# The projections of a second transformer block: tokens stationary, weights 512 wide, three fp32r passes

**Trace summary.** The page is one execution under the profiler, slowest core; times in us unless marked ns, Lnnn a source line. Parts: engine busy times, 40 slices in busy tenths (PEclk is TensorE's granted clock), DMA queues, the critical chain, the costliest instruction groups (busy, mean ns, idle before and its releaser), DMA issues.

```text
span 463.7 us, 7321 instructions; the slowest of 8 cores (458.8 to 463.7 us)
## 1 busy us (share of the span) xinstructions
PE 453.8 (98%) x2862; PEld 395.9 (85%) x2862; DVE 219.8 (47%) x413; ACT 228.7 (49%) x413; POOL 193.4 (42%) x118
## 2 busy tenths in 40 slices
PE   8899999999999999999999999999999999999997
PEld 7688887887788779778998989999999998878775
DVE  2797553545544566565646453333333221525322
ACT  3781672624325745796326755434444742335600
POOL 0006041322425005687723949988888820012300
PEclk9899999999999999999999999999999999999999
DMA  7980462222022023213643646656565699961001
GB/s 171 259 264 1 139 214 103 90 92 90 1 90 92 1 91 98 90 47 62 211 137 106 212 153 184 188 182 190 182 189 180 188 303 342 338 222 64 0 2 45
DMA packets 22970, 65.13 MB, mean 140 GB/s; under 512 B 3100, under 2 KB 8092, under 8 KB 22936
## 3 DMA queue, kind: packets, MB, share of 16 engines
q1 hardware_dynamic: 22392, 64.40, 43.6%
q10 hardware_dynamic: 544, 0.26, 0.2%
HBM read 62.04 MB, written 0.52 MB: 135 GB/s over the span
## 4 chain that ended last, share of the span: by engine, by line
PE 89%; DVE 3%; DMA 3%; ACT 2%; issue 1%; SPq 0%; DVEq 0%
PE ps L1774 15%; PE ps L1775 14%; PE ps L1776 14%; PE ps L2260 9%; PE ps L2148 9%; PE ps L1802 3%; PE ps L1981 3%; PE ps L2007 3%; PE ps L1832 3%; PE ps L1818 3%; DMA xin<-in_x 2%; PE ps L2245 1%; PE ps L2329 1%; PE ps L1853 1%; PE ps L1957 1%
## 5 line engine op out<-in xcount | busy, mean ns | idle before, releaser
L492 POOL TENSOR_TENSOR weights_a<-weights_in_a,weights_a 128x1024 fp32r<-128x1024 f32 x46 | 109.7, 2397 | 106.5 <-ACT weights_a L640 106.4
L1775 PE MATMUL ps<-xl,weights_a 128*128 128x258 f32 (+3 forms) x376 | 111.6, 297 | 0.0
L1775 PEld LDWEIGHTS ps<-xl,weights_a 128*128 128x128 f32 x376 | 71.1, 189 | 1.5
L1774 PE MATMUL ps<-xh,weights_a 128*128 128x258 f32 (+3 forms) x216 | 68.7, 318 | 0.0
L1776 PE MATMUL ps<-xh,weights_a 128*128 128x258 f32 (+3 forms) x216 | 66.3, 307 | 0.0
L640 ACT ACTIVATE weights_a<-weights_in_a 128x1024 fp32r<-128x1024 f32 x46 | 48.3, 1055 | 28.5 <-DMA weights_in_a<-in_w 28.5
L1774 PE MATMUL ps<-xl,weights_a 128*128 128x258 f32 (+1 forms) x176 | 49.9, 283 | 0.9 <-DVE xl L1570 0.9
L1776 PE MATMUL ps<-xl,weights_a 128*128 128x258 f32 (+1 forms) x176 | 49.5, 281 | 0.0
L1174 DVE TENSOR_TENSOR split_a<-ps,split_a 128x512 fp32r<-128x512 f32 (+1 forms) x32 | 21.0, 655 | 56.3 <-ACT split_a L659 56.3
L1774 PEld LDWEIGHTS ps<-xh,weights_a 128*128 128x128 f32 x216 | 40.7, 188 | 7.1 <-issue 5.6
L1776 PEld LDWEIGHTS ps<-xh,weights_a 128*128 128x128 f32 x216 | 40.6, 188 | 2.1
(11 more groups left out here) (290 smaller groups left out, 965.9 us busy)
## 6 DMA issues: line engine op xcount, KB each, us to landing
weights_in_a<-in_w SPq DMA_DIRECT2D x70, 512.0 KB, 4.5
weights_in_b<-in_w SPq DMA_DIRECT2D x20, 512.0 KB, 4.9
weights_in_c<-in_w SPq DMA_DIRECT2D x8, 512.0 KB, 8.8
xin<-in_x SPq DMA_DIRECT2D x5, 512.0 KB, 12.8
vback<-vtok SPq DMA_DIRECT2D x4, 448.0 KB, 3.4
xin<-in_x SPq DMA_DIRECT2D x3, 384.0 KB, 10.9
weights_in_a<-in_w SPq DMA_DIRECT2D x3, 384.0 KB, 10.4
xs<-in_x SPq DMA_DIRECT2D x1, 1032.0 KB, 10.1
```

Source lines behind the costliest of these rows:

```text
L492: pool.tensor_tensor(wlo[s][:, :, :], wraw[s][:, :, :], whf[s][:, :, :], ALU.subtract).then_inc(sig(f"w_lo{s}"), 1)
L1774: pe.matmul(dst, whi[s][:, k, :], a, start=(n == 0), stop=False)
L1775: pe.matmul(dst, whi[s][:, k, :], z, start=False, stop=False)
```

**Timings so far.**

- time, median of 3 runs: 464.21 us (463.88 to 465.75)
- span of the profiled execution (slowest core, 7): 463.7 us; the cores 458.8 to 463.7
- TensorE busy in the span: 453.8 us (98%)
- VectorE, ScalarE, GpSimd busy: 219.8, 228.7, 193.4 us
- granted TensorE clock, mean of core 7: 0.996
- start of the first projection of the changed part: 382.4 us
- busy between 390 and 450 us: TensorE 59.6 us, ScalarE 24.8 us, VectorE 24.3 us, GpSimd 7.6 us

**Reference program.**

```python
def shared_kv(x, ln_g, w_kv, k_norm_g, cos, sin):
    h = rmsnorm_2(x, ln_g)
    k, v = jnp.split(h @ w_kv, 2, axis=-1)              # 1024 -> 256 + 256, 4 heads of 64
    ...
    k = partial_rope(rmsnorm_2(k, k_norm_g), cos, sin)  # norm over 64, rotation of the first 16
    ...

def swa_sink_mixer(x, ln_g, w_in, q_norm_g, sinks, w_out, k_band, v_band, cos, sin):
    h = rmsnorm_2(x, ln_g)
    q, z = jnp.split(h @ w_in, 2, axis=-1)              # 1024 -> 1024 + 1024, 16 heads of 64
    q = partial_rope(rmsnorm_2(q, q_norm_g), cos, sin)
    ...
        # a block of 128 queries sees its own and the previous block of keys, window 128
        m = jnp.maximum(jnp.max(s, axis=-1, keepdims=True), sink)
        p = jnp.exp(s - m)
        denom = jnp.sum(p, axis=-1, keepdims=True) + jnp.exp(sink - m)
        o = jnp.einsum("bkgqc,bckd->bqkgd", p / denom, vb.astype(jnp.float32))
    ...
    return (o * jax.nn.silu(z)) @ w_out                 # 1024 -> 1024
```

**Change tried.** In the last layer, the weights of four blocks (512 output features) form a quad of four pieces, each with 256 input features, 512 KB like a block, fetched in runs of 1 KB. Each piece is split into fp32r halves in the slots of the other weights: ScalarE copies, GpSimd subtracts (VectorE for three pieces). Keys and values come from one quad for both token blocks, with tokens stationary, so they are token-major; keys go through the same steps as queries and are turned afterwards ("kr"), and the values are read straight from PSUM. The tokens' scaled features h2, h3 and the gated values y2 get low halves on VectorE. The scaling of probabilities by the softmax denominator moves from GpSimd to VectorE. A small table for the keys is made in the first block (`tables`). The output leaves in three transfers in place of four. The core of the diff:

```diff
+PIECE_ORDER = tuple(range(PIECES * QUAD_O)) + tuple(PIECES * (QUAD_O + _a) + _c for _c in range(PIECES) for _a in range(2))
+PIECE_SLOTS = (6, 7, 2, 3, 0, 1, 4, 5)
+VECTOR_PIECES = (5, 7, 9)
...
+            def piece(i):
...
+                if i >= 8:
+                    old = PIECE_ORDER[i - 8]
+                    if old % PIECES == PIECES - 1:
+                        ready(sy, QUAD_USE[old // PIECES])
+                    else:
+                        sy.wait_ge(sig("piece_used"), sum(a % PIECES < PIECES - 1 for a in PIECE_ORDER[:i - 7]))
...
+                sy.dma_start(wraw[s][:, :, :].rearrange("p (n k) m -> p n (k m)", n=4),
+                             wall[first:first + 4, :, 2 * P * c:2 * P * c + 2 * P].rearrange("n p d -> p n d"))\
+                    .then_inc(sig(f"w_in{s}"), 16)
...
+            def piece_lo(n):
+                s = PIECE_SLOT[n]
+                pool.wait_ge(sig(f"w_hi{s}"), PIECE_HALVES[n])
+                pool.tensor_tensor(wlo[s][:, :, :], wraw[s][:, :, :], whf[s][:, :, :],
+                                   ALU.subtract).then_inc(sig(f"w_lo{s}"), 1)
...
-            for g in range(4):
-                sink_scale(g)
+            for n in PIECE_ORDER:
+                if n not in VECTOR_PIECES:
+                    piece_lo(n)
...
(ScalarE, in its order)
+            keys_read()
+            group_square(0)
+            part_hi(10)
+            group_norm(0)
+            values_read()
+            part_hi(11)
+            query_read(0)
+            group_square(1)
+            keys_other()
+            part_hi(12)
+            group_norm(1)
+            part_hi(13)
+            query_read(1)
+            query_in(0)
+            group_square(2)
+            part_hi(14)
+            part_hi(15)
+            group_norm(2)
+            part_hi(16)
             sink_exp(0)
...
+            part_hi(17)
             sink_exp(1)
             gate_read(0)
+            part_hi(18)
+            query_in(1)
             band_copy(0)
...
+            part_hi(19)
+            band_copy(1)
+            part_hi(20)
+            sink_exp(2)
+            part_hi(PIECE_ORDER[21])
+            part_hi(PIECE_ORDER[22])
+            sink_exp(3)
+            part_hi(PIECE_ORDER[23])
+            part_hi(PIECE_ORDER[24])
             gate_read(1)
...
(VectorE, in its order)
+            group_sum(0)
+            group_rotate(0)
+            group_sum(1)
+            keys_own()
+            group_rotate(1)
+            group_sum(2)
+            group_rotate(2)
             sink_max(0)
-            sink_sum(0)
             sink_max(1)
...
+            sink_scale(0)
+            sink_scale(1)
...
(TensorE)
-            def band_block(b, n, use):
...
-            def own_pair(b, use, tokens, first=0, last=KC, gated=False):
...
+            def quad(q, chunk, uses, tokens, done, adds=False):
...
+                pe.wait_ge(sig(f"w_lo{s}"), PIECE_HALVES[n])
+                high, low = (t[s].rearrange("p (n k) m -> p n k m", k=2) for t in (whi, wlo))
+                for k in (2 * chunk, 2 * chunk + 1):
+                    pe.wait_ge(*done(k))
+                    for b, use in enumerate(uses):
...
+                        pe.matmul(bank(use), hi, high[:, :, w, :], start=(k == 0 and not adds), stop=False, skip_group_check=adds)
+                        pe.matmul(bank(use), hi, low[:, :, w, :], start=False, stop=False, skip_group_check=adds)
+                        ins = pe.matmul(bank(use), lo, high[:, :, w, :], start=False, stop=(k == KC - 1), skip_group_check=adds)
...
-            band_block(B_K2, 0, "bk0")
-            band_block(B_K2, 1, "bk1")
+            band_quad(0)
             emptied(pe, f"p{KC - 1}")
-            both("rnorm2", ones, ssx[:, 0:BAND], BAND)
-            both("rtok", ssx[:, BAND - OWN:BAND], ones[:, 0:2], 2)
-            pe.wait_ge(sig("h3_done"), KC)
-            own_pair(B_Q2, "bq0", h3)
-            pe.wait_ge(*marked("k2_sq"))
-            both("kn", blkones, kt[:, :, :].rearrange("p a b -> p (a b)"), HALF)
-            own_pair(B_Q2 + 2, "bq1", h3)
-            pe.wait_ge(*marked("k2_norm"))
-            both("kt", perm, k2[:, :, :].rearrange("p a b -> p (a b)"), HALF)
-            band_block(B_V2, 0, "bv0")
-            band_block(B_V2, 1, "bv1")
+            open_bank("rtok")
...
+            for c in range(1, PIECES):
+                band_quad(c)
+            for c in range(PIECES):
+                own_quad(QUAD_Q, c)
+            own_quad(QUAD_Q + 1, 0)
+            keys_turn()
+            for c in range(1, PIECES):
+                own_quad(QUAD_Q + 1, c)
             query_turn(0)
-            own_pair(B_Q2 + 4, "bq2", h3)
+            own_quad(QUAD_Z, 0)
             band_scores(0)
-            own_pair(B_Q2 + 6, "bq3", h3)
+            own_quad(QUAD_Z, 1)
             band_scores(1)
-            values_turn()
-            own_pair(B_Z2, "bz0", h3)
+            own_quad(QUAD_Z, 2)
+            own_quad(QUAD_Z, 3)
+            query_turn(1)
             band_turn(0)
-            own_pair(B_Z2 + 2, "bz1", h3)
-            query_turn(1)
+            own_quad(QUAD_Z + 1, 0)
             band_turn(1)
             band_scores(2)
-            own_pair(B_Z2 + 4, "bz2", h3)
+            own_quad(QUAD_Z + 1, 1)
+            band_values(0)
             band_scores(3)
-            band_values(0)
+            own_quad(QUAD_Z + 1, 2)
+            own_quad(QUAD_Z + 1, 3)
             gate_turn(0)
-            own_pair(B_Z2 + 6, "bz3", h3)
             band_turn(2)
             band_values(1)
             gate_turn(1)
             band_turn(3)
-            for n in range(4):
+            for n in range(2):
                 residual(n)
-            for k in range(0, KC, 2):
-                if k in (2, 4):
-                    band_values(k // 2 + 1)
-                for n in range(4):
-                    own_pair(B_OUT3 + 2 * n, f"f{n}", y2, k, k + 2, True)
+            for c in range(PIECES):
+                if c in (1, 2):
+                    band_values(c + 1)
+                for a in range(2):
+                    out_quad(a, c)
```

More of the change, by code:

```diff
@@ L97 @@
                for _b in range(len(SLOT))]
[L101 to L105, removed]
+QUAD_KV, QUAD_Q, QUAD_Z, QUAD_O = 0, 1, 3, 5
+PIECES = 4
+PIECE_ORDER = tuple(range(PIECES * QUAD_O)) + tuple(PIECES * (QUAD_O + _a) + _c for _c in range(PIECES) for _a in range(2))
+PIECE_SLOTS = (6, 7, 2, 3, 0, 1, 4, 5)
+PIECE_SLOT = {_n: PIECE_SLOTS[_i % 8] for _i, _n in enumerate(PIECE_ORDER)}
+PIECE_IN = {_n: 1 + _i // 8 + max([SLOT_TURN[_b] for _b in range(SPLIT) if SLOT[_b] == PIECE_SLOT[_n] and _b not in B_V],
+                                  default=0) for _i, _n in enumerate(PIECE_ORDER)}
+PIECE_HALVES = {_n: 1 + _i // 8 + max([HALVES_TURN[_b] for _b in range(SPLIT) if SLOT[_b] == PIECE_SLOT[_n]], default=0)
+                for _i, _n in enumerate(PIECE_ORDER)}
+VECTOR_PIECES = (5, 7, 9)
 TOKEN_BANKS = (0, 1, 2, 3, 4, 5)
@@ L308, in build @@
         ident, blkones = cst[:, C_ID:C_ID + P], cst[:, C_BLK:C_BLK + P]
-        perm, ones = cst[:, C_PERM:C_PERM + P], cst[:, C_ONES:C_ONES + P]
+        ones = cst[:, C_ONES:C_ONES + P]
         late = cst[:, C_LATE:C_LATE + P]
@@ L368, in weight_hi, with piece_hi, own_tokens @@
             copy(whi[s][:, :, :], wraw[s][:, :, :]).then_inc(sig(f"w_hi{s}"), 1)
+        def piece_hi(eng, copy, n):
+            s = PIECE_SLOT[n]
+            eng.wait_ge(sig(f"w_in{s}"), 16 * PIECE_IN[n])
+            copy(whi[s][:, :, :], wraw[s][:, :, :]).then_inc(sig(f"w_hi{s}"), 1)
+        def own_tokens(b):
+            return slice(0, OWN) if b else slice(OWN, BAND)
         block = ctx.enter_context(nc.Block())
@@ L404, in pair @@
                     sy.wait_ge(sig("cy_lo"), KC)
-                for m in range(2):
-                    sy.dma_start(raw[s][:, m, :, :].rearrange("p k m -> p (k m)"), wall[b + m])\
-                        .then_inc(sig(f"pair_in{s}"), 16)
+                q, c = divmod(n, PIECES)
+                first = B_K2 + 4 * q
+                sy.dma_start(wraw[s][:, :, :].rearrange("p (n k) m -> p n (k m)", n=4),
+                             wall[first:first + 4, :, 2 * P * c:2 * P * c + 2 * P].rearrange("n p d -> p n d"))\
+                    .then_inc(sig(f"w_in{s}"), 16)
             def tokens(done, k, part):
@@ L451, in _ @@
                 sy.dma_start(mx[:, 4 * h:4 * h + 4, :], memT[:, 4 * h:4 * h + 4, :]).then_inc(sig(f"mem_in{h}"), 16)
-            for b in STAGE1[2:17]:
+            for b in STAGE1[2:10]:
+                weights(b)
+            block_used(sy, B_MEM + 3)
+            sy.dma_start(rope_rows[0:ROT, :, :], rope[0:ROT, :, 0:OWN]).then_inc(sig("rope_in"), 16)
+            for b in STAGE1[10:17]:
                 weights(b)
@@ L468, in _ @@
             weights(B_OUT1 + 3)
-            for b in range(B_OUT1 + 5, SPLIT):
+            for b in range(B_OUT1 + 5, SPLIT - 2):
                 weights(b)
-            sy.wait_ge(sig("cy_lo"), KC)
```

(162 more changed lines are left out.)

248 lines of the change are left out of this document (93 added, 155 removed), and 9 rows, old and new, of tables (CONV_BANKS, _ring).

**Forecast.** The prediction took the second half of the second block, from 382.4 us on, to be bound by TensorE. Its sum was 464.2 - 13.4 (TensorE work) + 8 (waits) = 458.8 us, between 451.5 and 465.5 us.

**Effect.** Slower: a run takes 7.0% more time than it did.

The changed kernel takes 496.87 us (median of 5 runs, 496.39 at the lowest) against 464.21 us: 1.070 times the time before, 95% interval 1.0675 to 1.0728. It is slower by 32.7 us. In some executions of any kernel the cores of one die show a lower granted clock and take longer (one of these five, 519.5 us); the ratios and their intervals leave such executions out, and so does the time of the experiment pool_slim_load_full.

What follows compares the result with a forecast made beforehand.

Steps and rivals of the forecast that it cites:

- TensorE had 13.4 us less to do in the last layer: Last layer, from 382.4 us: matmuls 11.1 us less, dropped steps about 2.7 us less, a key turn about 0.4 us more.
- the forecast 0.23 us: Last layer's projections: each of 192 fp32r matmuls of 512 columns takes 0.230 us, 44.2 us in all.
- a copy takes 1.06 us on ScalarE and a subtraction 2.40 us on GpSimd, and GpSimd keeps up: Last layer's weight pieces: 28 copies are 30 us, 25 subtractions 60 us; GpSimd keeps up because attention lies between.
- 8 us come back as waits: Last layer: waits of 3 us at first query turn, 3 us before first probability turn, 2 us late for pieces and gates.
- nothing changes ahead of the last layer: Everything before 382.4 us: unstated assumption; the sum has no term for it.
- the clock stays full: Last layer's TensorE work: unstated assumption; the sum has no term for a lower clock.
- ScalarE's fixed order: Last layer: copies queued with exponentials delay GpSimd and softmax; 16 us of waits, about 467 us; slower by over 0.5%: 0.13.

Runs made afterwards that it cites:

- pool_slim_load_full: Changed kernel, GpSimd subtractions cut to 16 of 1,024 columns, low halves omitted, each followed by a 992-column two-tensor subtraction nobody waits for: 492.2 us, 1.0596 times before.

**Why the prediction was wrong.**

The prediction was 458.8 us (451.5 to 465.5) and faster; 496.9 us and slower was measured. It took 13.4 us of TensorE work off and gave 8 us of waits back.

**The main cause.** The change puts 25 subtractions on GpSimd (63.9 us) beside VectorE's norm, rotation, feature and softmax operations, and an operation of VectorE that reads two SBUF operands ended only about when the GpSimd operation beside it did. A 128x512 multiplication took 0.69 us before and 2.16 to 2.73 us on the mean after, and TensorE waited for VectorE. With the subtractions cut to 16 of 1,024 columns each, the kernel took 471.0 us; with nearly equally long GpSimd work that nobody waits for put back behind them, 492.2 us. So at least 21 of the 32.7 us are this hold, with the waits and the low clock that follow from it. The Trainium skill ("SBUF — State Buffer", "Who interferes with whom") says that a VectorE instruction with two SBUF inputs contends with a GpSimd instruction that reads SBUF, and that with at most one SBUF input, outside a two-port mode, it does not; by that rule the rows would look as they do, and the trace agrees (2.09 us beside 0.41 us under one GpSimd operation).

**That TensorE had 13.4 us less to do in the last layer: right but for 0.6 us.** From 382 us on it did 78.7 us of work before and 67.4 us at full clock after. Of those, 1.8 us still belong to the stage in front of it (0.3 us before), so the layer itself shrank by 12.8 us. The three-pass matmul of 512 columns took the forecast 0.23 us.

**That a copy takes 1.06 us on ScalarE and a subtraction 2.40 us on GpSimd, and GpSimd keeps up: right, with the subtraction a little low.** They took 1.05 and 2.5 to 2.7 us, and no wait of TensorE was for GpSimd.

**That 8 us come back as waits: this step failed.** It listed three places (3 us ahead of the first query turn, 3 us ahead of the first turn of probabilities, 2 us late in the stage). There the waits were 2.3 us for the key turn and 6.7 us for the query turns; 4.9 us for the first probabilities; and late in the stage 5.5 us for the gate turn and 3.1 us for the banks of the output. Each was mis-sized, because the sum had no term for VectorE, neither for its new work nor for the hold: from 382 us on it was busy for 28.1 us before, 45.0 us with the subtractions cut down and 73.5 us in the changed kernel. A fourth place, 7.1 us at the token sums, was not on the list at all: VectorE's eight new low halves of the features of 256 tokens took 2.0 us each at the median (0.48 us with GpSimd cut down) and delayed the last sum. Idle time grew by 29.7 us from 382 us on.

**That nothing changes ahead of the last layer: assumed without saying, and wrong by 3.6 us.** No term stood for it. At the median of the eight cores the layer starts at 382.8 us in place of 379.2 us. The small table of the keys' factors, made in the first block, shifts the PSUM banks of the work behind it; near 206 us TensorE waits 2.4 us in place of 1.2 us, and the mean clock of the 16 us around it falls from 1.00 to 0.79 or 0.89, on every core. The traces of every kernel with the table show it and those of the two without do not; no run takes the table alone away.

**That the clock stays full: assumed without saying, and wrong.** In the last layer, behind the long waits the granted clock stood at half (0.50 to 0.55), the level of 1.2 GHz, and the same matmul took 0.43 us in place of 0.23. That cost 12.6 us, as much as the whole saving in TensorE work. Before, TensorE's only wait in this stage was 0.4 us and its clock full throughout.

**That ScalarE's fixed order is the strongest way to the other side, at 467 us: second in line.** With the subtractions cut down the kernel took 471.0 us, and 461.05 us with the copies (and VectorE's three subtractions) cut down too: 8 to 10 us, as the kernel before measured beside them differed by 0.9 us. With the copies alone cut down in the changed kernel, and GpSimd's operations 52.2 us in place of 63.9 us in all, one run took 488.7 us; how much of these 8 us is the copies' is not known. Without any work on the pieces the kernel was 3.3 us faster than the kernel before, not 13.4: 7.8 us of idle time stay (76.7 us from 382 us to the end, 68.9 us busy, against 3.0 us idle before), and the 3 us ahead of the layer are lost there too. That the idle time stays because the chains have less TensorE work above them is likely, but no run shows it.

**What stays open.** ScalarE waited 5.7 us for one piece's transfer near 400 us in the changed kernel; no run took that away, though behind that copy it still waited 0.4 us for TensorE. How the 21 us or more of the hold split between waiting and low clock is known from the traces only (idle 12.1 us with the short subtractions against 32.7 us in the changed kernel, low clock 4.6 against 12.6 us), not from a run of its own.

**What to carry to other kernels.**

Before work is moved to an idle GpSimd, list the VectorE operations that will run beside it and have two SBUF operands: each can last as long as GpSimd's operation and its own together (here 0.2 to 0.7 us became 2.1 to 2.7 us), and a chain of such operations (six in each rotation here) adds its excess to whatever waits for it. A gain in TensorE work is worth only what the other engines' chains leave of it, and a gap behind which the granted clock falls is paid twice. A new small operation in a rotation of PSUM banks can move a wait elsewhere: compare the start of the changed part on all cores, not on one. The row to look for in a profile is a VectorE group whose mean differs from the same shape's elsewhere.

**What the runs showed of the hardware.**

- Operations of VectorE with one operand in PSUM and the other in SBUF passed a running GpSimd operation unharmed (0.41 us for 128x256, 0.69 us for 128x512).
- An operation of VectorE with one SBUF operand was held too in some forms: the cast of 128x256 elements from fp32 to fp32r took 0.90 and 0.84 us beside GpSimd's subtractions and 0.29 us without.
- The hold goes both ways: VectorE's own subtraction of a piece, begun at 397.29 us under one of GpSimd's, took 2.56 us in place of 1.22 us, and GpSimd's next one, begun at 398.73 us, took 3.36 us in place of 2.40 us.
- A tiny operation pays as much as a large one: 128x64 elements took 2.27 us with GpSimd busy and 0.22 us without.
- GpSimd's subtraction over 992 columns took 1.92 us with both inputs from the same place and 2.37 us with inputs from two tensors.
- TensorE idle for 7.1 us up to 393.8 us found its clock at 0.50 and kept it until about 401 us, though it was busy throughout from 394 us. The Trainium skill ("TensorE: Matmul & The Clock Gate", "What's actually happening") says that the clock is throttled by default and that activity releases it; the stretch agrees, with 0.51 on the mean over its 7 us.
